# One exponential per pair of attention units, with score banks in two pairs, in a transformer layer on eight cores

## The edit

Two units (the two key/value heads for one key block) become one exponential of 128x1024 over a pair of banks; the two pairs of banks are PS[0] and PS[1], used in turn. Score matmuls signal once per pair, p_ok counts pairs, and the destination is a tile twice as wide over the same memory. PV moves to banks 4 and 5, transposes to bank 5. The tables of slots of all four engines are new.

```diff
--- before.py
+++ after.py
@@ -65,58 +65,58 @@
 PRE = [("lx", n) for n in range(4)] + [("kv", t) for t in range(8)] + [("rp", j) for j in range(2)] + [("gate", n) for n in range(8)] + [("rp", j) for j in range(2, 6)] + [("lg", m) for m in range(8)]
 
 PE_AT = {
-    "gate0": (range(1, 4), [3, 61, 86]),
...
-    "mixt": (range(0, 8), [32, 49, 72, 84, 101, 120, 128, 137]),
...
+    "gate0": (range(1, 4), [3, 66, 85]),
...
+    "mixt": (range(0, 8), [33, 48, 71, 84, 97, 118, 127, 137]),
...
     "out": (range(0, 2), [136, 138]),
-    "pv": (range(0, 64), [9, 15, 16, 17, 22, 24, 25, 28, 30, 31, 33, 35, 37, 38, 40, 41, 47, 50, 51, 54, 55, 56, 58, 59, 65, 70, 71, 73, 74, 77, 78, 79, 81, 82, 83, 85, 89, 92, 93, 94, 98, 100, 102, 104, 105, 106, 110, 112, 114, 117, 118, 121, 123, 124, 125, 126, 127, 129, 130, 131, 132, 133, 134, 135]),
...
-    "s": (range(2, 75, 2), [1, 2, 5, 8, 12, 14, 19, 26, 29, 34, 42, 43, 44, 46, 48, 52, 53, 57, 60, 64, 66, 68, 75, 76, 80, 87, 88, 90, 99, 103, 107, 109, 111, 115, 116, 119, 122]),
+    "pv": (range(0, 64), [8, 9, 12, 13, 21, 22, 26, 27, 28, 29, 31, 32, 37, 38, 40, 42, 46, 47, 49, 50, 54, 56, 57, 58, 63, 65, 67, 68, 72, 74, 76, 77, 78, 79, 81, 82, 86, 87, 91, 94, 96, 98, 100, 102, 103, 104, 108, 112, 115, 116, 119, 121, 123, 124, 125, 126, 128, 129, 130, 131, 132, 133, 134, 135]),
...
+    "s": (range(2, 75, 2), [0, 2, 4, 6, 10, 16, 18, 20, 24, 35, 36, 39, 41, 44, 51, 52, 55, 59, 60, 61, 62, 64, 70, 75, 88, 89, 90, 92, 99, 101, 109, 110, 111, 113, 114, 120, 122]),
 }
 ACT_AT = {
-    "a0": (range(1, 4), [8, 57, 79]),
...
-    "exp": (range(0, 76), [0, 1, 2, 4, 5, 6, 9, 11, 13, 14, 16, 17, 19, 22, 23, 24, 25, 27, 28, 29, 30, 33, 34, 35, 36, 37, 38, 40, 41, 42, 43, 44, 45, 46, 47, 48, 49, 51, 53, 54, 55, 56, 60, 61, 63, 64, 67, 68, 69, 70, 71, 73, 74, 75, 78, 80, 81, 83, 86, 88, 91, 92, 93, 94, 95, 96, 97, 98, 99, 100, 101, 102, 103, 104, 105, 106]),
...
-    "sqrt": (range(1, 4), [31, 72, 90]),
-    "tanh0": (range(1, 4), [3, 50, 76]),
...
+    "a0": (range(1, 4), [8, 38, 51]),
...
+    "exp": (range(0, 75, 2), [0, 1, 3, 4, 7, 10, 12, 14, 16, 20, 21, 22, 23, 25, 27, 28, 29, 30, 31, 32, 33, 34, 36, 41, 44, 47, 48, 52, 53, 57, 61, 62, 63, 64, 65, 66, 67, 68]),
...
+    "sqrt": (range(1, 4), [18, 46, 60]),
+    "tanh0": (range(1, 4), [2, 35, 49]),
...
 }
 DVE_AT = {
...
-    "norm": (range(0, 16), [5, 7, 15, 16, 24, 25, 28, 32, 34, 40, 44, 50, 52, 53, 56, 57]),
...
-    "scan0": (range(1, 4), [21, 38, 48]),
...
+    "norm": (range(0, 16), [4, 8, 14, 15, 21, 22, 25, 28, 34, 39, 44, 50, 52, 53, 55, 56]),
...
+    "scan0": (range(1, 4), [23, 38, 47]),
...
     "x1": (range(0, 1), [60]),
 }
 POOL_AT = {
...
-    "pdma": (range(0, 7), [4, 7, 9, 10, 11, 18, 22]),
...
+    "pdma": (range(0, 7), [4, 5, 12, 13, 16, 17, 21]),
     "prope": (range(6, 10), [0, 1, 2, 3]),
...
 }
 
 
@@ -136,7 +136,6 @@
     if _what in ("rp", "mod"):
         GEN.append((_what, _c))
 
-S_BANK = [0, 1, 2, 5]
 BANK = {use: (k + 2) % 6 for k, use in enumerate(PRE)}
 BANK.update({use: 6 + k % 2 for k, use in enumerate(GEN)})
 BEFORE = {b: a for a, b in zip(PRE, PRE[6:])}
@@ -252,6 +251,8 @@
         RPS = [carve(XB, 58560 + 4096 * i, 2048, F32) for i in range(2)] + [carve(XA, 30720, 2048, F32), RD[:, 7, :].bitcast(F32)]
         PT = [carve(XB, 56512 + 1024 * i, 1024, BF16) for i in range(8)] + [carve(XA, 59904 + 1024 * i, 1024, BF16) for i in range(2)]
         PT += [RF[:, 1 + i // 4, :].bitcast(BF16)[:, (i % 4) * 512:(i % 4) * 512 + 512] for i in range(8)]
+        PT2 = [carve(XB, 56512 + 2048 * i, 2048, BF16) for i in range(4)] + [carve(XA, 59904, 2048, BF16)]
+        PT2 += [RF[:, 1 + i // 2, :].bitcast(BF16)[:, (i % 2) * 1024:(i % 2) * 1024 + 1024] for i in range(4)]
         wdn = XB[:, :].bitcast(BF16).rearrange("p (c n) -> p c n", c=32)
         RDH = [RD[:, 4 * i:4 * i + 4, :].rearrange("p a n -> p (a n)") for i in range(2)]
         A32 = carve(XA, 32768, 8192, BF16)
@@ -417,29 +418,28 @@
                 pe_before(pe, use)
                 pe.matmul(bank(BANK[use]), lhsT=gatew[:, (gi * 2 + dd) * 4 + c, :], rhs=XCB[c % 2][:, th * 512:(th + 1) * 512], start=True, stop=True).then_inc(gate_mm, 1)
 
-        def pe_S(pe, k):
-
-            if k >= 4:
-                pe.wait_ge(p_ok, k - 2)
-            if k == 38:
+        def pe_S(pe, j):
+
+            if j >= 2:
+                pe.wait_ge(p_ok, j - 1)
+            if j == 19:
                 pe.wait_ge(rp_out, 10)
-            m, col, slot, ctx = UNITS[k]
+            m, col, slot, ctx = UNITS[2 * j]
             i = m // 2
-            out = [bank(S_BANK[(k + g) % 4]).rearrange("p (c n) -> p c n", c=4) for g in range(2)]
+            out = [bank(2 * (j % 2) + g).rearrange("p (c n) -> p c n", c=4) for g in range(2)]
             for g in range(2):
                 ins = pe.matmul(out[g], lhsT=kT[g * 64:(g + 1) * 64, col:col + 128], rhs=qT[g * 64:(g + 1) * 64, :, i * 128:(i + 1) * 128], start=True, stop=slot is None)
-                if slot is None:
-                    ins.then_inc(s_ok, 1)
             if slot is not None:
                 mk = masks[:, (i % 2) * 2 + slot, :].unsqueeze(1).broadcast_to([128, 4, 128])
                 for g in range(2):
-                    pe.matmul(out[g], lhsT=ident[:], rhs=mk, start=False, stop=True).then_inc(s_ok, 1)
+                    ins = pe.matmul(out[g], lhsT=ident[:], rhs=mk, start=False, stop=True)
+            ins.then_inc(s_ok, 1)
 
         def pe_PV(pe, m, c):
 
             i, g = m // 2, m % 2
             if c == 0:
-                pe.wait_ge(p_ok, GROUP[m][-1] + 1)
+                pe.wait_ge(p_ok, GROUP[m][-1] // 2 + 1)
                 if m >= 2:
                     pe.wait_ge(mixa_ok, m - 1)
                 if m >= 3 and g == 1:
@@ -447,13 +447,13 @@
                     pe.wait_ge(mixc_ok, i)
             for k in GROUP[m]:
                 vb = UNITS[k][1] // 128
-                ins = pe.matmul(bank(3 + g)[:, c * 65:c * 65 + 65], lhsT=PT[k % NPT][:, c * 128:(c + 1) * 128], rhs=V[:, vb, g, :], start=k == GROUP[m][0], stop=k == GROUP[m][-1])
+                ins = pe.matmul(bank(4 + g)[:, c * 65:c * 65 + 65], lhsT=PT[k % NPT][:, c * 128:(c + 1) * 128], rhs=V[:, vb, g, :], start=k == GROUP[m][0], stop=k == GROUP[m][-1])
             ins.then_inc(pv_ok, 1)
 
         def pe_mixT(pe, i):
 
             pe.wait_ge(mixa_ok, 2 * i + 2)
-            bb = bank(4).bitcast(BF16)
+            bb = bank(5).bitcast(BF16)
             for c in range(4):
                 ins = pe.transpose(out=bb[:, c * 128:(c + 1) * 128], in_=MIXS[i % 2][:, c * 128:(c + 1) * 128], identity=ident[:])
             ins.then_inc(mixt_ok, 1)
@@ -541,7 +541,7 @@
             pe_S(pe, 0)
             for what, c in PE_ORDER:
                 if what == "s":
-                    pe_S(pe, c)
+                    pe_S(pe, c // 2)
                 if what == "pv":
                     pe_PV(pe, c // 4, c % 4)
                 if what == "mixt":
@@ -561,7 +561,7 @@
                 if what == "out":
                     if c == 0:
                         pe.wait_ge(d_wout, 16)
-                        pe.wait_ge(p_ok, NU)
+                        pe.wait_ge(p_ok, NU // 2)
                         pe.wait_ge(mixl_ok, 4)
                         pe.wait_ge(mixc_ok, 2)
                     else:
@@ -623,12 +623,13 @@
                 ins.then_inc(g_mm, 1)
 
 
-        def act_exp(act, k):
-            m, col, slot, ctx = UNITS[k]
-            act.wait_ge(s_ok, k + 1)
-            if k >= NPT:
-                act.wait_ge(pv_ok, 4 * (UNITS[k - NPT][0] + 1))
-            act.activation(out=PT[k % NPT], in_=bank(S_BANK[k % 4]), func=AF.Exp, scale=0.125, bias=vcol(V_CTXB) if ctx else 0.0).then_inc(p_ok, 1)
+        def act_exp(act, j):
+
+            m, col, slot, ctx = UNITS[2 * j]
+            act.wait_ge(s_ok, j + 1)
+            if 2 * j >= NPT:
+                act.wait_ge(pv_ok, 4 * (UNITS[2 * j + 1 - NPT][0] + 1))
+            act.activation(out=PT2[j % (NPT // 2)], in_=PS[j % 2][:, :], func=AF.Exp, scale=0.125, bias=vcol(V_CTXB) if ctx else 0.0).then_inc(p_ok, 1)
 
         def act_lxcp(act, c, th):
             act.wait_ge(lx_mm, 2 * c + th + 1)
@@ -742,7 +743,7 @@
             act.wait_ge(rp_out, 6)
             for what, c in ACT_ORDER:
                 if what == "exp":
-                    act_exp(act, c)
+                    act_exp(act, c // 2)
                 if what == "sq":
                     act_sq(act, c)
                 if what[:4] == "tanh":
@@ -827,11 +828,11 @@
         def dve_mixc(dve, i):
             dve.wait_ge(mixt_ok, i + 1)
             dve.wait_ge(gemv_ok, 2)
-            dve.tensor_copy(out=mixT[:, 0:4, i * 128:(i + 1) * 128], in_=bank(4).bitcast(BF16)[:, 0:512].rearrange("p (c n) -> p c n", c=4)).then_inc(mixc_ok, 1)
+            dve.tensor_copy(out=mixT[:, 0:4, i * 128:(i + 1) * 128], in_=bank(5).bitcast(BF16)[:, 0:512].rearrange("p (c n) -> p c n", c=4)).then_inc(mixc_ok, 1)
 
         def dve_norm(dve, m):
```

(75 more changed lines are left out.)

## The program it belongs to

```python
def latent_attention(q, k, v, k_ctx, v_ctx, sink):
    ...
    def one_block(args):
        ...
        valid = ((k_idx[None, :] >= 0) & (k_idx[None, :] < T)
                 & (jnp.abs(q_idx[:, None] - k_idx[None, :]) <= WINDOW))
        s_loc = jnp.einsum('bqkgd,bskd->bkgqs', qi, kl).astype(jnp.float32) * scale
        s_loc = jnp.where(valid, s_loc, NEG_INF)
        s_ctx = jnp.einsum('bqkgd,bskd->bkgqs', qi, k_ctx).astype(jnp.float32) * scale
        logits = jnp.concatenate([s_loc, s_ctx, sink_logits(sink, s_loc.shape)], axis=-1)
        p = jax.nn.softmax(logits, axis=-1)
        ...
        return (jnp.einsum('bkgqs,bskd->bqkgd', p_loc, vl)
                + jnp.einsum('bkgqs,bskd->bqkgd', p_ctx, v_ctx))
    ...

def rglru_coeffs(xc, w_r, b_r, w_i, b_i, lam):
    ...
    r = jax.nn.sigmoid(jnp.einsum('btnc,ncd->btnd', xb, w_r).reshape(B, T, LRU_W) + b_r)
    ig = jax.nn.sigmoid(jnp.einsum('btnc,ncd->btnd', xb, w_i).reshape(B, T, LRU_W) + b_i)
    log_a = LRU_C * r.astype(jnp.float32) * jax.nn.log_sigmoid(lam.astype(jnp.float32))
    a = jnp.exp(log_a)
    u = jnp.sqrt(-jnp.expm1(2.0 * log_a)) * (ig * xc).astype(jnp.float32)
    return a, u

def trunk_layer(...):
    ...
    h = rmsnorm(x, g_pre_mix[l]) * (1.0 + scale1) + shift1
    z = h @ w_in[l]
    q, k, v, lx, lg = jnp.split(z, ...)
    ...
    lru = (hs_f + hs_b).astype(x.dtype) * jax.nn.gelu(lg)
    mix = jnp.concatenate([attn, lru], axis=-1) @ w_out[l]
    x = x + gate1 * rmsnorm(mix, g_post_mix[l])
    h2 = rmsnorm(x, g_pre_mlp[l]) * (1.0 + scale2) + shift2
    f = jnp.square(jax.nn.relu(h2 @ mlp_w_up[l])) @ mlp_w_down[l]
    x = x + gate2 * rmsnorm(f, g_post_mlp[l])
```

## Baseline

| | |
|---|---|
| time, median of 3 runs | 480.65 us (480.2 to 532.49) |
| the profiled execution, its own time | 468.03 us |
| its span on the slowest core | 466.5 us |
| TensorE busy | 394.3 us (85%) |
| ScalarE busy | 217.3 us (47%) |
| VectorE busy | 209.5 us (45%) |
| GpSimd busy | 89.5 us (19%) |
| the chain that ended last | TensorE 72%, DMA 11%, ScalarE 6%, VectorE 5%, issue 5% |

### Its profile

The page is one execution under the profiler, slowest core; times in us unless marked ns, Lnnn a source line. Parts: engine busy times, 40 slices in busy tenths (PEclk is TensorE's granted clock), DMA queues, the critical chain, the costliest instruction groups (busy, mean ns, idle before and its releaser), DMA issues.

```text
span 466.5 us, 7007 instructions; the slowest of 8 cores (462.9 to 466.5 us)
## 1 busy us (share of the span) xinstructions
PE 394.3 (85%) x2365; PEld 198.4 (43%) x2403; DVE 209.5 (45%) x289; ACT 217.3 (47%) x405; POOL 89.5 (19%) x102
## 2 busy tenths in 40 slices
PE   0069598988987656799889999999999999999995
PEld 0067373433443333344536444444444444444442
DVE  0234174862379685869774444334430222012222
ACT  0854067758798899828764433333330111101111
POOL 1603045954425604310001001100000000000000
PEclk9997888999998575999999999999999999999998
DMA  7999998840299993078997956999602111222211
GB/s 227 239 167 169 167 167 170 209 91 0 42 157 207 214 172 72 0 164 244 211 233 145 157 112 105 151 172 168 129 1 90 59 77 46 90 92 90 85 52 45
DMA packets 13379, 60.52 MB, mean 130 GB/s; under 512 B 1792, under 2 KB 4512, under 8 KB 8736
## 3 DMA queue, kind: packets, MB, share of 16 engines
q0 software_dynamic: 5584, 35.59, 46.1%
q1 hardware_dynamic: 7760, 24.48, 15.7%
HBM read 86.20 MB, written 9.45 MB: 205 GB/s over the span
## 4 chain that ended last, share of the span: by engine, by line
PE 72%; DMA 11%; ACT 6%; DVE 5%; issue 5%; POOL 0%; DVEq 0%; another core or an unknown queue 0%; ACTq 0%; SPq 0%; POOLq 0%
PE ps L603 24%; PE ps L620 24%; DMA RD<-mod_w_p 8%; PE ps L370 4%; PE ps L467 4%; PE ps L399 3%; PE ps L430 2%; DMA vecs_s<-vecs 2%; PE ps L450 2%; PE ps L515 2%; PE ps L436 1%; ACT XB L631 1%; PE ps L479 1%; PE ps L326 1%; PE ps L418 1%
## 5 line engine op out<-in xcount | busy, mean ns | idle before, releaser
L620 PE MATMUL ps<-XB,XA 128*128 128x512 bf16 x502 | 110.1, 379 | 0.5
L620 PEld LDWEIGHTS ps<-XB,XA 128*128 128x128 bf16 x512 | 50.1, 98 | 60.4
L1010 DVE TENSOR_TENSOR XA<-STG 128x512 bf16<-128x512 f32 x64 | 44.2, 692 | 64.5 <-ACT STG L782 64.5
L782 ACT ACTIVATE STG<-ps 128x512 f32<-128x512 f32 x64 | 38.0, 597 | 69.6 <-PE ps L603 65.4
L603 PE MATMUL ps<-RC,RD 128*128 128x512 bf16 x250 | 55.3, 379 | 0.3
L802 ACT ACTIVATE STG<-ps 128x1024 bf16<-128x1024 f32 x7 | 7.2, 1023 | 85.9 <-PE ps L620 73.7
L1020 DVE SCALAR_TENSOR_TENSOR STG<-ps,stat,RF 128x1024 f32<-128x1024 f32 x7 | 9.0, 1283 | 81.4 <-ACT stat L806 81.4
L603 PEld LDWEIGHTS ps<-RC,RD 128*128 128x128 bf16 x256 | 25.1, 98 | 30.2
L603 PE MATMUL ps<-RC,XA 128*128 128x512 bf16 x125 | 28.0, 379 | 1.9 <-DVE RC L917 1.7
L370 PE MATMUL ps<-RC,XA 128*128 128x512 bf16 x124 | 28.1, 379 | 0.5 <-DVE modc L814 0.3
L603 PE MATMUL ps<-RC,STG 128*128 128x512 bf16 x126 | 28.3, 379 | 0.1
(11 more groups left out here) (212 smaller groups left out, 600.6 us busy)
## 6 DMA issues: line engine op xcount, KB each, us to landing
XB<-w_down_p POOLq DMA_DIRECT2D x8, 1024.0 KB, 21.8
XA<-mod_w_p POOLq DMA_DIRECT2D x5, 1024.0 KB, 16.9
XB<-mod_w_p POOLq DMA_DIRECT2D x4, 1024.0 KB, 17.2
RD<-w_up_p POOLq DMA_DIRECT2D x4, 1024.0 KB, 17.3
STG<-x_scratch SPq DMA_DIRECT2D x8, 512.0 KB, 3.2
y<-STG SPq DMA_DIRECT2D x7, 512.0 KB, 2.6
RD<-mod_w_p POOLq DMA_DIRECT2D x3, 1024.0 KB, 32.0
STG<-x_p SPq DMA_DIRECT2D x1, 2048.0 KB, 10.0
```

The lines of the kernel that those rows point to most:

```text
L620: ins = pe.matmul(PS[t % 4][:, hf * 512:(hf + 1) * 512], lhsT=actT[:, c, t * 128:(t + 1) * 128], rhs=wdn[:, c, hf * 512:(hf + 1) * 512], s ...
L782: act.activation(out=RL[n % 4], in_=bank(n % 4 if n < 12 else n % 8), func=AF.Relu).then_inc(f_relu, 1)
L1010: dve.tensor_tensor(out=actT[:, c, th * 512:th * 512 + 512], in0=rl, in1=rl, op=ALU.mult).then_inc(f_act, 1)
```

## Measured

The kernel now needs 0.56% more time.

Over 24 runs of each kernel the ratio of the changed kernel to the kernel before is 1.0056, with a 95% interval of 1.0040 to 1.0072: slower by half a per cent, where 1.7% faster was forecast. The medians (472.38 us after, 475.13 us before) do not show it, because some executions of both are disturbed on one die; the ratio leaves those out. The profiled execution took 471.57 us, its span is 469.9 us.

A forecast was written before the change was run, and what follows sets the result against it. ScalarE was taken to set the pace over the longer part of the attention stage; 8.3 us saved there, 1 us of new waits and perhaps 1 us of clock back sum to 8.3 us off: 472.4 us, range 464.5 to 479.5 us.

The forecast's parts named there:

- nothing was added on another engine: Attention stage: merging removes exponential instructions on ScalarE and adds no work on any other engine.
- The saving on ScalarE: Attention-stage exponentials, priced by duration: 48.8 us before, 40.5 us after, so ScalarE loses 8.3 us, nearly all on the path.
- ScalarE sets the pace: Over the longer part of about 102 to 200 us, ScalarE is the limit: 9.98, 9.74, 9.94 us busy in three 10 us slices.
- The largest wait that the prediction read: Attention stage: TensorE loses time to ScalarE, the largest such wait being score matmuls behind an exponential, 6.1 us.
- The clock was forecast to give 1 us back: Where TensorE no longer stands behind ScalarE, it may keep the high clock for longer: perhaps 1 us back.
- The coarser handshake: Attention stage: an exponential waits for both halves of its pair and frees both banks only at its end; 1 us new waits.
- the warning: Handshake and new orders make TensorE wait for exponentials, low clock lasts, stage grows 10 us to 491; over 2% slower: 0.06.

## Looking back

### Why the prediction was wrong

The forecast was 8.3 us less; the kernel took 0.56% more, some 2.6 us. That the median after, 472.38 us, is almost the forecast of 472.4 us is luck: the forecast was counted down from 480.65 us, the median of only three runs, which is 475.13 us over 24, and the saving that it subtracts did not come.

**The main cause: a late block of TensorE's instructions.** The prediction held that nothing was added on another engine. That step failed. The new order of pieces put many small matmuls close together just when the transfers of weights fill the DMA engines. From 130 to 138.8 us TensorE issued 129 matmuls and 128 weight loads on core 4, as many as a block of 256 instructions, against 65 and 64 before. The next block of 16 KB comes through the DMA engines, whose busy share was 1.0, and landed at about 141 us. On five of eight cores TensorE stood idle for 1.9 to 3.8 us after the 27th matmul of a piece of 32 that has no wait inside. The stage took 99.2 to 101.8 us on those five and 94.4 to 95.0 us on the three others, and the slowest core sets the time. With 100 waits that are already met, put where TensorE idles near the start, the stand was gone on all cores, the stage took 94.7 to 96.4 us, and the kernel went from 1.0056 to 0.9955 of the time before. With 256 instructions in front, one whole block, the stand was back at the same matmul on five cores. With each wide exponential split in two again, the same 100 waits took the stand off all eight cores and the ratio from 1.0025 to 0.9936. The stand is the cause of the measured slowdown.

**Why the block was late is read from the traces and not tested alone.** In the kernel before, two transfers of 1 MB of weights start 6.4 us apart on core 4, the DMA engines have a lull between them (busy share 0.54 from 130 to 132 us), and the block lands at 129.9 to 136.3 us on the eight cores. In the changed kernel they start 1.8 us apart, and it lands at 135.3 to 141.1 us. With the 100 waits it lands at 121.6 to 126.6 us, before the transfers fill the engines, and nothing stands. No run moved the transfers alone, so how much is theirs, and how much the denser matmuls', stays open.

**The stand costs more than its length.** The five cores took 4 to 7 us longer for the stage than the other three, for a stand of 1.9 to 3.8 us. ScalarE ran dry behind it (idle for 4.5 us, until score matmuls came), and the clock was at its low level for longer. The three stretches of core 4 of the changed kernel around the stand show it, then core 2 of the same execution, without a stand, from 142.6 us on:

```profile
130.00:138.80 8.80, 8.27 (x129) 4.91 (x128) 6.28 (x12) 7.49 (x9) 2.94 (x6) 1.00 1.04 164
138.80:142.60 3.80, 0.06 (x3) 0.05 (x2) 0.00 (x0) 0.68 (x1) 0.00 (x0) 0.84 1.01 224
142.60:200.00 57.40, 42.22 (x353) 19.46 (x352) 39.87 (x62) 47.82 (x53) 20.57 (x19) 0.65 0.77 149
```

```profile
142.60:200.00 57.40, 43.41 (x382) 21.05 (x379) 40.36 (x68) 45.42 (x53) 18.17 (x14) 0.70 0.81 157
```

TensorE runs at full clock up to the stand, all engines come to a stop in it, and behind it the mean granted clock is 0.65, against 0.70 in the same stretch of the core without a stand. How the 3 to 4 us beyond the stand divide between the clock and the emptied pipeline was not measured.

**The saving on ScalarE was mis-sized: 8.3 us forecast, 3.1 us of busy time measured, 1.3 us of it in the stage.** The forecast took the durations, 597 or 704 ns for an exponential of 128x512 against 1,020 or 1,127 ns for one of 128x1024. The durations were right (1,022 and 1,113 ns measured), the subtraction was not, because back-to-back activations overlap. The timeline of ScalarE before, where one start follows the other without idle time:

```profile
188.66 1.08 ACT L631 ACTIVATE XB<-ps 128x512 bf16<-128x512 f32 x2
189.63 1.09 ACT L631 ACTIVATE XA<-ps 128x512 bf16<-128x512 f32 x2
190.58 2.45 ACT L631 ACTIVATE RF<-ps,vecs_s 128x512 bf16<-128x512 f32 x4
```

and after:

```profile
189.29 1.02 ACT L632 ACTIVATE XB<-ps 128x1024 bf16<-128x1024 f32 x1
190.21 1.02 ACT L632 ACTIVATE XA<-ps 128x1024 bf16<-128x1024 f32 x1
191.11 2.12 ACT L632 ACTIVATE RF<-ps,vecs_s 128x1024 bf16<-128x1024 f32 x2
```

Two narrow ones take 189.63 - 188.66 = 0.97 us from start to start, one wide one 190.21 - 189.29 = 0.92 us. With the bias tile four narrow ones last 2.45 us, so three distances are 2.45 - 0.70 = 1.75 us and a pair takes 1.17 us; two wide ones last 2.12 us, so one takes 2.12 - 1.11 = 1.01 us. With 0.05 us for each of 22 pairs and 0.16 us for each of 16 the merging is worth an estimated 3.7 us of a ScalarE that never idles. Its busy time, in which an overlap counts once, fell from 217.3 to 214.2 us over the whole span, by 3.1 us. The Trainium skill, in "ScalarE: Activation LUTs", section "What ACT_TABLE_LOAD costs", says that back-to-back ACTIVATEs overlap by about 93 ns; the trace agrees, with 597 ns of duration and 0.485 us from start to start, an overlap of about 0.11 us. Of the 3.1 us, 1.3 arrived: without the stand the stage took 95.3 us with wide and 96.6 us with split exponentials. ScalarE is not the limit throughout.

**"ScalarE sets the pace" was true, but not alone.** From 130 to 200 us ScalarE was busy for 63.4 us on core 4 before and for 56.0 us after, and the stage on that core still grew by 2.0 us. The largest wait that the prediction read, 6.1 us of score matmuls behind exponentials, was the sum of five waits; the longest was 4.1 us. After the change the waits of score matmuls behind exponentials were still 7.7 us in all on core 4, against 9.1 before.

**The clock was forecast to give 1 us back; it took 1.9 us.** In the mixed stage it gave nothing: on core 2, without a stand, the mean granted clock from 130 to 200 us was 0.76, and 0.78 before. In the output projection, which the change does not touch, seven of eight cores had a stretch of 3.4 us at the low level: 35.4 us instead of 33.4 us from first to last matmul. TensorE idles there for about 2 us before a group of transposes in both kernels (1.98 us before and 1.94 us after on core 4); before, the clock stayed at the high level behind that gap on all eight cores. The stretch also came on seven or eight cores in the kernels with wide exponentials and 100 or 128 more instructions, on three with wide exponentials in the old orders (on a fourth such a stretch began just before the output projection), and on none in the two kernels with split exponentials and the new orders. What decides it was not found.

**The coarser handshake was put at 1 us, and the warning was of waits for exponentials and a stage 10 us longer.** Wide exponentials and paired banks in the old orders gave a stage of 101.0 us (mean) against 99.6 us before, and a ratio of 1.0074. So without the new orders the stage did grow, but by 1.4 us, and not by longer waits for exponentials (all of TensorE's are 8.7 us on core 4, 9.7 before). In the changed kernel they are 12.6 us: the products with V now wait for 4.9 us where they waited for 0.6, so there were 3 us more and not 1. They are 13.1 us with split exponentials and the 100 waits too, so it is not the width that makes them. The new orders, which the warning suspected too, were what made the wide form pay (95.3 us of stage without the stand). With the new orders, the 100 instructions and split exponentials the kernel took 0.9936 of the time before, so most of what there was to win lay in the orders and in the place of the block's end, not in the merging. The 100 instructions were not tried in the kernel before, so these two are not told apart.

### What to carry to other kernels

Price a merged instruction by the distance from start to start, read where the engine does not idle, not by its duration. When an order is changed, look for stands that no wait explains, the same instruction on several cores, and hold them against the packets of the instruction queue: a dense run of small matmuls in the middle of saturated weight transfers can outrun it, and moving the ends of the blocks by 100 instructions in idle time tests it. Look for short ones too: 0.7 us on the same instruction is the same stand. Compare cores of one execution before comparing kernels; here the split into some 462 us and 465 to 470 us pointed to the stand before any experiment.

### What the runs showed of the hardware that was not expected

- A block of 16 KB of instructions that came late stopped TensorE for 0.7 to 3.8 us, on 18 cores of three kernels at the same instruction. On the cores looked at, the DMA engines were full for the 8 us before (busy share 1.04 on core 4 of the changed kernel from 130 to 138.8 us); where it landed before the transfers began, nothing stood.
- A wait on a semaphore that is already met costs TensorE about 0.106 us: 128 of them took 13.6 us.
- The same gap of about 2 us in TensorE's work was followed by 3.4 us at the low clock on seven of eight cores in one kernel, and by none in the other.
